# Silu of a convolution on ScalarE's own function, token sums on GpSimd, and mixed blocks rounded one granule later

### Which function is being tuned?

```python
h = rmsnorm(x, norm1_g[l])
z = h @ w_in[l] + b_in[l]
mq, mk, mv, mo, mi, mf, fq, fk, fv, ff, gm, gf = jnp.split(z, split_points, axis=-1)

qk = jax.nn.silu(causal_depthwise_conv(jnp.concatenate([mq, mk], axis=-1), conv_w[l], conv_b[l]))
mq, mk = qk[..., :W_M], qk[..., W_M:]
...
mix = jax.nn.sigmoid(gm) * (y_m @ w_br_mlstm[l]) + jax.nn.sigmoid(gf) * (y_f @ w_br_fox[l])
x = x + mix @ w_out[l]
```

### Which lines change?

- Silu of the convolution: before, ScalarE made tanh(u/2) and VectorE (1 + tanh) * u, which is twice Silu, with the factor put right in `QK_SCALE`. After, ScalarE makes Silu(u) in one instruction, straight into `q_m` and `k_m`.
- The eight steps of the token sums for attention's q and k move from VectorE (during the values' projection) to GpSimd, which begins after the fourth block's convolution. Their high and low parts are made earlier (three granules ahead of the forget branch's values and on), and lie elsewhere.
- ScalarE's rounding of mixed block b comes one granule later, behind the next granules' weights; it no longer waits for `used` there.

```diff
-                return R + 4 * K * (8 + n if n < 2 else 12 + n if n < 6 else 14 + n)
+                return R + 4 * K * (20 + n if n < 2 else 12 + n if n < 4 else 4 + n if n < 6 else 10 + n)
...
@@ GpSimd
+            def first_token_sums(step):
+
+                b12, b21, b22 = ((low_k, high_t), (high_k, low_t), (high_k, high_t))
+                out, a, b, op = ((0, (hT_hi, b22), (hT_lo, b22), ALU.add),
+                                 (1, (hT_hi, b12), (hT_lo, b12), ALU.add),
+                                 (2, 0, 1, ALU.subtract),
+                                 (1, 1, (hT_hi, (low_k, low_t)), ALU.subtract),
+                                 (1, 1, (hT_lo, (low_k, low_t)), ALU.subtract),
+                                 (0, 0, 1, ALU.subtract),
+                                 (2, (hT_hi, b21), 0, ALU.subtract),
+                                 (2, 2, (hT_lo, b21), ALU.add))[step]
...
+                pool.wait_ge(*((t_step, step) if step else (conv_tap, CONV_K * POOL_SUMS_AT)))
+                if step == 0:
+                    pool.wait_ge(norm[0]["hT_lo_ready"], 2 * ROWS)
+                if step == 6:
+                    pool.wait_ge(t_lo_ready, 2)
+                pool.tensor_tensor(t_sum[0][out][:, :, :], tile(a), tile(b), op).then_inc(t_step, 1)
...
+            for step in range(8):
+                first_token_sums(step)
@@ ScalarE
-            def conv_tanh_of(b):
+            def qk_of(b):
 
                 act.wait_ge(conv_tap, CONV_K * (b + 1))
-                if b >= 2:
-                    act.wait_ge(qk_ready, b - 1)
-                act.activation(work[2 + b % 2][:, :], work[b % 2][:, :], ACT.Tanh, scale=0.5).then_inc(conv_tanh, 1)
+                act.activation((q_m if b < KB else k_m)[:, b % KB, :], work[b % 2][:, :], ACT.Silu).then_inc(qk_ready, 1)
...
-                if i == 0:
-                    take_t_hi(3, 8, 0)
...
+            def take_mix_hi(b):
+                act.wait_ge(mix_step, 3 * b + 3)
+                act.activation(mixT_hi[:, b, :], mix_sum[b % 2][:, :], ACT.Copy, scale=0.5).then_inc(mix_hi_ready, 1)
...
                         hi_ahead(g + 4 * k)
+                        if k == 0:
+                            take_mix_hi(2 * c - 1)
...
                         hi_ahead(g + n)
+                        if n == 0:
+                            take_mix_hi(1)
...
                     hi_ahead(g + j)
                     if c >= 2 and j == 0:
                         gate_tanh_pair(c, 2)
-                    act.wait_ge(used, g + j + 1)
-                    act.wait_ge(mix_step, 3 * b + 3)
-                    act.activation(mixT_hi[:, b, :], mix_sum[b % 2][:, :], ACT.Copy, scale=0.5).then_inc(mix_hi_ready, 1)
+                    if j == 1:
+                        take_mix_hi(b - 1)
 
             for n in range(6):
                 split_hi(G_OUT + AHEAD + n)
+                if n == 0:
+                    take_mix_hi(7)
@@ VectorE
-            def qk_of(b):
-
-                dve.wait_ge(conv_tanh, b + 1)
-                dst = (q_m if b < KB else k_m)[:, b % KB, :]
-                dve.scalar_tensor_tensor(out=dst, in0=work[2 + b % 2][:, :], scalar=1.0, in1=work[b % 2][:, :],
-                                         op0=ALU.add, op1=ALU.mult).then_inc(qk_ready, 1)
-
...
-                for step in FQ_T_STEPS_AT.get(g - G_FV, ()):
-                    token_sums(step, 0)
...
-                if i == 0:
-                    take_t_lo(3, 4, 0)
...
-            QK_SCALE = 0.25 * DH_M ** -0.5
+            QK_SCALE = DH_M ** -0.5
...
-FQ_T_STEPS_AT = {0: (0, 1, 2, 3, 4, 5), 3: (6, 7)}
-FQ_T_HI_AT = {1: ((2, 3),), 2: ((0, 5), (1, 6))}
-FQ_T_LO_AT = {2: ((2, 1), (0, 2), (1, 3))}
+FQ_T_HI_AT = {-3: ((2, 3),), -2: ((0, 5),), -1: ((1, 6),), 2: ((3, 8),)}
+FQ_T_LO_AT = {-2: ((2, 1),), -1: ((0, 2),), 0: ((1, 3),), 3: ((3, 4),)}
+POOL_SUMS_AT = 4
```

### What does the profiler show before the change?

One profiled execution on the slowest core, in us unless ns is written; L12 is line 12 of the kernel. 1 busy time (PEld: TensorE's weight loads), 2 busy tenths in 40 slices (PEclk: granted clock), 3 DMA queues, 4 the chain that ended last, 5 costly groups with the idle time before them and its releaser, 6 DMA issues.

```text
span 755.6 us, 12161 instructions
## 1 busy us (share of the span) xinstructions
PE 744.4 (99%) x4899; PEld 660.0 (87%) x4899; DVE 564.9 (75%) x859; ACT 326.2 (43%) x512; POOL 24.1 (3%) x51
## 2 busy tenths in 40 slices
PE   8999999999999999999999999999999999999996
PEld 7988889988676788898889899999999998888885
DVE  5878899867978587986357799999999998533124
ACT  6553235655555352443335444444444446333211
POOL 4000000012100000000000000000000000000000
PEclk9999999999999999999999999999999999999999
DMA  8433304401111111517412313333333234322302
GB/s 248 146 111 112 108 4 140 141 28 57 57 56 58 51 62 56 169 57 260 157 56 59 109 56 112 113 112 112 112 102 89 92 110 167 112 98 71 110 2 111
DMA packets 61805, 75.29 MB, mean 100 GB/s; under 512 B 3682, under 2 KB 49842, under 8 KB 61748
## 3 DMA queue, kind: packets, MB, share of 16 engines
q1 hardware_dynamic: 61744, 74.50, 30.5%
q10 hardware_dynamic: 4, 0.00, 0.0%
HBM read 72.40 MB, written 2.10 MB: 99 GB/s over the span
## 4 chain that ended last, share of the span: by engine, by line
PE 68%; DVE 3%; issue 2%; ACT 1%; POOLq 0%; POOL 0%; ACTq 0%; DVEq 0%
PE bank L1626 21%; PE bank L1627 21%; PE bank L1628 21%; PE bank L1924 1%; PE bank L1886 1%; PE bank L1907 1%; DVE w_lo L979 1%; DVE t_lo L1075 0%; PE bank L1893 0%; ACT w_hi L591 0%; PE bank L1639 0%; DVE t_sum L1071 0%; PE bank L1890 0%; DVE mix_sum L1475 0%; DVE s_sum L1093 0%
## 5 line engine op out<-in xcount | busy, mean ns | idle before, releaser
L979 DVE TENSOR_TENSOR w_lo<-stage,w_hi 128x1024 fp32r<-128x1024 f32 (+1 forms) x125 | 136.9, 1105 | 98.3 <-ACT w_hi L591 89.4
L1626 PE MATMUL bank<-hT_hi,w_hi 128*128 128x256 f32 (+1 forms) x572 | 182.6, 319 | 0.1
L1628 PE MATMUL bank<-hT_hi,w_lo 128*128 128x256 f32 (+1 forms) x572 | 179.9, 314 | 0.0
L1627 PE MATMUL bank<-hT_lo,w_hi 128*128 128x256 f32 (+1 forms) x572 | 179.8, 314 | 0.0
L591 ACT ACTIVATE w_hi<-stage 128x1024 fp32r<-128x1024 f32 x126 | 120.8, 963 | 117.9 <-PE bank L1628 111.5
L1626 PE MATMUL bank<-t_hi,w_hi 128*128 128x256 f32 x432 | 122.5, 283 | 1.3 <-DVE w_lo L979 1.3
L1627 PE MATMUL bank<-t_lo,w_hi 128*128 128x256 f32 x432 | 122.3, 283 | 0.0
L1628 PE MATMUL bank<-t_hi,w_lo 128*128 128x256 f32 x432 | 122.2, 283 | 0.0
L1628 PEld LDWEIGHTS bank<-hT_hi,w_lo 128*128 128x128 f32 x572 | 109.0, 191 | 6.8
L1626 PEld LDWEIGHTS bank<-hT_hi,w_hi 128*128 128x128 f32 x572 | 109.1, 191 | 6.7 <-issue 0.3
L1627 PEld LDWEIGHTS bank<-hT_lo,w_hi 128*128 128x128 f32 x572 | 109.1, 191 | 5.8
(11 more groups left out here) (221 smaller groups left out, 1093.8 us busy)
## 6 DMA issues: line engine op xcount, KB each, us to landing
stage<-in_w_in SPq DMA_DIRECT2D x21, 1024.0 KB, 5.2
stage<-in_w_gate SPq DMA_DIRECT2D x11, 1024.0 KB, 5.4
stage<-in_w_up SPq DMA_DIRECT2D x11, 1024.0 KB, 5.3
stage<-in_w_down SPq DMA_DIRECT2D x22, 512.0 KB, 4.5
stage<-in_w_out SPq DMA_DIRECT2D x4, 1024.0 KB, 8.2
x_nat<-in_x SPq DMA_DIRECT2D x4, 512.0 KB, 5.7
stage<-in_w_br_mlstm SPq DMA_DIRECT2D x4, 512.0 KB, 3.5
stage<-in_w_br_fox SPq DMA_DIRECT2D x4, 512.0 KB, 4.6
```

What stands on the lines that cost most here:

```text
L979: dve.tensor_tensor(ring_part(w_lo, g), staged(g), ring_part(w_hi, g).bitcast(F32), ALU.subtract).then_inc(lo_split, 1)
L1626: pe.matmul(o, a_hi, b_hi, start=first, stop=False)
L1627: pe.matmul(o, a_hi, b_lo, start=False, stop=False)
L1628: return pe.matmul(o, a_lo, b_hi, start=False, stop=last)
```

### What were the times without the change?

| what | before |
|---|---|
| time of the profiled execution, its span | 757.35 us, 755.6 us |
| busy: TensorE, VectorE, ScalarE, GpSimd | 744.4, 564.9, 326.2, 24.1 us |
| VectorE busy in 50 to 60, 60 to 70 us (convolution) | 9.75, 9.59 of 10 us |
| TensorE busy in each 10 us from 10 to 180 us | 10.00 of 10 us |
| TensorE busy in 180 to 190, 190 to 200 us | 9.27, 9.70 of 10 us |
| TensorE waiting for low parts of weights, whole span | 1.3 us in 2 waits, the longest 1.1 us |
| one Silu step of VectorE (128 x 512), one step of the token sums (128 x 1024) | 0.68, 1.22 us |
| one load of a ScalarE function table | 1.28 us |

### What was predicted before the run?

The prediction took TensorE to bound the kernel and counted only 1.2 us from its 1.44 us hole between 300 and 310 us: 757.4 less 1.2 gives 756.2 us, range 755.4 to 757.7 us.

### Did it help?

The kernel now needs 0.67% more time.

The changed kernel takes 762.63 us (median of 6 runs, 761.51 to 763.48), the kernel before in the same comparison 757.54 us (757.22 to 757.77). The ratio is 1.0067, 95% interval 1.0057 to 1.0077: 5.1 us slower.

What follows compares the result with a forecast made beforehand.

Steps and rivals of the forecast that it cites:

- What the change takes from VectorE before 150 us: Eight combining steps of 0.68 us and eight token sums of 1.22 us on VectorE; their removal gives TensorE nothing back.
- The later rounding of mixed blocks: At TensorE's 1.44 us hole between 300 and 310 us, ScalarE rounds weights before the mixed block; counted 1.2 us.
- VectorE's work back to back: VectorE works without pause from 301.66 us on; allowing for a rest, 1.2 us of the 1.44 us hole counted.
- VectorE's two idle times of 1.71 and 1.28 us: Before 296.63 and 301.66 us: first goes, second shrinks by about 0.5 us, together 2.2 us, more than the hole.
- GpSimd's sums take some 2.5 us each and are done in time: Eight sums on GpSimd from about 45 us, 20 us in all; first rounded sum wanted near 75 us.
- So I expect little contention.: VectorE's subtraction at 10.96 us, at the end of a GpSimd one, took its usual 0.69 us; little contention expected.
- The strongest way to slower: GpSimd's sums or ScalarE's Silu table switches late, weights held up, TensorE waits some 2 us: 759.4 us; slower 0.11.

### Why was the prediction wrong?

The prediction gave 756.2 us (755.4 to 757.7) and put 0.11 on slower; measured were 762.63 us. The main cause of the slower time: **GpSimd's sums of 128 x 1024 keep VectorE from its work: an instruction of VectorE with its operands in SBUF that meets a running one stands until that sum is over.** VectorE's instructions took 10.0 us longer in all between 44 and 62 us, and TensorE, for which they work, waited 4.36 us. With the eight sums back on VectorE, and the rest of the change kept, the kernel took 755.52 us. With six sums of the same size added to that kernel on GpSimd, which nobody reads, it took 761.64 us, with the same lengthening of VectorE's instructions and the same wait.

Step by step:

- *What the change takes from VectorE before 150 us (eight steps of Silu, eight sums) lies off the path.* Right as far as the runs show. In the kernel before TensorE was busy for all 10 us of every 10 there, and Silu on ScalarE in addition to the later mixed rounding moved the time by 0.2 us (755.75 to 755.52 us). Three more table loads of 1.28 us cost nothing that shows.
- *The later rounding of mixed blocks closes most of TensorE's hole of 1.44 us between 300 and 310 us; counted 1.2 us.* Right in mechanism and a little small in size: on the kernel before, the later rounding alone gave 755.75 us against 757.65 us, and the hole closed wholly. The prediction had left 0.2 us of the hole for VectorE's work back to back; nothing of it was left. VectorE's two idle times of 1.71 and 1.28 us shrank to one of 0.53 us, where some 0.8 had been expected.
- *GpSimd's sums take some 2.5 us each and are done in time.* Right: 2.4 to 2.5 us where nothing held them, six of them done by 60.06 us, the first rounded at 77.20 us.
- ***"So I expect little contention."*** This step failed: the sum of the prediction has no term for what GpSimd's sums cost VectorE, and they cost it 10.0 us and the kernel 7.1 us (762.63 against 755.52 us). It rested on a subtraction of VectorE that took its usual 0.69 us at 10.96 us. That row could not carry it, for two reasons. It overlapped GpSimd's instruction (9.73 to 11.00 us) by 0.04 us only. And it read one operand from a bank of PSUM. In the changed kernel, too, four additions that read a bank took their usual 2.48 us for all four beside a sum of GpSimd, while a low part with both operands in SBUF, 2.4 us later, took 3.40 us in place of 1.22.
- *The strongest way to slower: sums or tables come late, in-order engines wait, 2 us, 759.4 us.* It was on the right side, but with another mechanism and too small: the sums were early, the table loads cost nothing that shows, and it was GpSimd's running at all that cost.

How 10.0 us of VectorE became 7.1 us of the end (762.63 less 755.52 us): the result of 0.20 us for which TensorE waited, the log of the forget gates, stood behind the convolution in VectorE's order. With the sums on VectorE it was ready at 53.50 us, and TensorE's product over it began at 57.64 us, so VectorE was 4.1 us ahead. In the changed kernel it was ready at 61.51 us, 8.0 us later; of the 10.0 us, 1.3 had fallen into an idle time in which VectorE would have waited for ScalarE, and the rest of the difference is that this execution ran ahead by some 0.6 us. TensorE asked for it at 57.20 us and waited 4.36 us.

After that hole TensorE ran at the lower of its two clock levels. The four small products took 0.5 us more, and the thirteen behind them, 0.43 us apart in place of 0.23, took 2.5 us more. 4.4 and 3.0 are 7.4 us; TensorE had reached the hole 0.4 us earlier than with the sums on VectorE, and 7.0 us are left, near the 6.9 by which the two spans differ (760.8 and 753.9 us). With those small products one block later in TensorE's program, the changed kernel took 761.22 us, 1.4 us less and no more; 3.6 us of waits came back at other products.

The later rounding and Silu had given back 2.1 us together (757.65 to 755.52 us), which leaves 5.1 us net.

The profile of the kernel before did hold a row that tells this. VectorE, with the neighbouring GpSimd instruction (timelines, start and length first):

```profile
178.61 0.69 DVE L1321 TENSOR_TENSOR work<-work,head_rs 128x512 f32<-128x512 f32 x1 [0.91 <-POOL head_rs L546]
...
190.38 1.35 DVE L1321 TENSOR_TENSOR work<-work,head_rs 128x512 f32<-128x512 f32 x1
```

```profile
190.14 1.04 POOL L553 TENSOR_TENSOR work<-work 128x512 f32<-128x512 f32 x1 [0.55 <-DVE work L1312]
```

The same instruction takes 0.69 us alone and 1.35 us where GpSimd works beside it from 190.14 to 191.18 us. It ends at 191.73 us, 0.55 us after GpSimd's, and began 0.24 us after it. Both its operands are in SBUF. The mean of the four such instructions is 0.86 us, in which this does not stand out.

The Trainium skill states the rule on its page "SBUF — State Buffer", section "Who interferes with whom": a VectorE instruction with two SBUF inputs contends with a GpSimd instruction that reads SBUF, and one with at most one SBUF input outside the two-port modes does not. The traces here agree on both sides: 3.40 us in place of 1.22 for the first kind, 2.48 us for four as usual for the second. The same page, section "SBUF: two separate sides", says that whoever starts first holds the shared ports for its whole instruction and the other fully blocks. The trace agrees: 48 columns took 2.35 us in place of 0.19, until the running sum was over.

### What carries over to other kernels?

- Before work is moved to GpSimd, look up what VectorE does at that time. If its instructions read only SBUF, each of them may wait for the whole of GpSimd's instruction; here eight additions of 1.22 us that VectorE had time for were moved away, and it cost 7.1 us.
- To judge contention from a trace, take a row with the same kinds of operands (SBUF or PSUM) and with a full overlap in time, and compare it with the same instruction elsewhere. The mean of a group can hide it.
- In an engine that works in order, put what others wait for ahead of what waits for others: ScalarE's rounding of a mixed block, moved behind the next weights, closed a hole of 1.44 us of TensorE.

### What did the runs show of the hardware?

- Beside sums of 128 x 1024 on GpSimd the blocking went by whole instructions and both ways: a VectorE instruction on 48 columns took 2.35 us in place of 0.19, and a GpSimd sum that began while VectorE's low part was under way took 3.27 us in place of 2.4. Not every overlap costs: in the kernel before, a `tensor_scalar` of 128 x 128 at 192.63 us took 0.29 us beside a GpSimd instruction on 4 columns that lasted 1.01 us, and 0.29 us elsewhere too.
- An instruction with one tensor operand is caught too: the convolution's first step (a tensor and two columns of scalars, 128 x 512) took 2.62 us in place of 0.54. The Trainium skill's page "SBUF — State Buffer", section "Who interferes with whom", counts `tensor_scalar` among those that can enter a two-port mode and then contend, when the operands meet the conditions of that mode. The trace agrees with the contention.
- A hole of 4.36 us in TensorE's work was followed by a granted clock of 0.50 (1.2 GHz) from 62 to 66 us and 1.00 from 68 us on. The same hole in the kernel with six unused sums on GpSimd was followed by products 0.43 us apart up to some 66 us only. In the changed kernel with its small products one block later there were two holes, of 1.08 and 2.53 us, and the clock was 0.75, 0.50 and 0.90 in the three stretches of 2 us from 72 us on. Against the kernel with the sums on VectorE these three kernels lost 7.1, 6.1 and 5.7 us with waits of 4.4, 4.4 and 3.6 us: the holes cost 1.4 to 1.6 times their length here.
